# A decoder block on eight cores: key products out of the x phase, halo steps moved, another warm-up

## The chip, the cores and the metric

The program runs on the 8 cores of one Trainium2 chip. Every core runs the same instructions on its own 128 rows of the sequence, with no traffic between cores. The time is that of the slowest core, in device microseconds (us): 373.33 us in the median of 3 runs (372.14, 373.33 and 385.53). Cores 0 to 3 and 4 to 7 are on one die each.

Engines: PE (TensorE) multiplies matrices, DVE (VectorE) and ACT (ScalarE) work on elements, POOL (GpSimd) too, and SP issues most DMAs. A "pair" is two PSUM banks, 1024 float32 columns; there are four.

## The reference, cut to what matters

```
xn   = rms_norm(h, norm_mix_g)                   # h = x, (1024, 1024)
proj = xn @ w_in                                 # q k v iq ik iw ch cb cc gates
dots  = einsum('bqhd,bsd->bqhs', iq, ik)         # 8 index heads, one index key
score = einsum('bqhs,bqh->bqs', relu(dots), iw)  # causal mask
top_val, top_idx = top_k(score, 256)             # 256 keys for each query
logits over the chosen keys, softmax, times v    # 8 heads of 64
branch_a = attn @ w_attn_out
branch_c = (cb * causal_dwconv(cc * ch)) @ w_conv_out
h = h + (g_a * branch_a + g_c * branch_c) @ w_o
up = causal_dwconv(rms_norm(h, norm_ffn_g) @ w_up)
h = h + (silu(gt) * val) @ w_down
return rms_norm(h, norm_final_g)
```

Both convolutions look two rows back, so each core also computes two extra rows, the "halo", through the whole attention.

## The kernel before, in words

Every engine's instructions stand in one order written out by hand; `schedule()` lists PE's products in that order, and semaphores join the engines. Products with all 1024 tokens (`three`, L509 to L511) split both factors into a high and a low part and multiply three times; each is 128x128 by 128x512. The others are plain float32 (`chunk_product`, L519).

**Start.** PE multiplies ones by ones (L550) while the first bytes come in, sums the squares of its own rows (L555), and computes iq from four weight chunks (L519). Then x arrives in eight blocks: ACT rounds each into `xg_hi` (L882), DVE writes the rest into `xg_lo` (L1347) and counts `gained_lo`. For each block PE makes 6 matmuls for the index key (`"ik"`, L509 to L511), and for the first four blocks 6 more for the first key chunk (`("k", 0)`).

**Index scores.** When ik is out, ACT and DVE split it (`ik_hi` L898, `ik_lo` L1373 to L1377). PE then makes the dots of the eight index heads (L593, L595), with rests of key chunk 0 between some. ACT takes the relu (L936), DVE adds each head into the score (L1391).

**Keys.** PE computes key chunks 1, 2 and 3 (`all_tokens`), 16 steps of 3 matmuls each. Between their steps stand small products: `n0_bc` (the row norms, L613), `hdots` (halo dots, L619), `v7`, `hscore` (halo scores, L637) and `hcol` (halo scores turned into columns, L645). DVE makes `hs` from `hscore` (L1428 to L1430). ACT sends `hs` to DRAM and back to every partition as `s_bc` (L956, L958), and copies `hcol` into `s_col` (L963). With both, POOL (L1208 to L1213) and DVE (L1445 to L1449) rank the halo keys. POOL also scales key chunks 2 and 3 between its ranks, after ACT has copied them out of PSUM (`raw_keys`, L908); the pair of key chunk 3 is the one that the first convolution product needs.

**Top-k.** DVE finds 256 maxima of 1024 scores in 32 rounds of 8 (L1422, L1423), with other work between them. After round 22 it masks the halo logits `hl` (L1481, L1474), which frees their pair. PE makes `hl` (L699) after gates and convolution, then four weight chunks of v (448-wide matmuls, L509 to L511); the last pair of v is the pair of `hl`. The logits of the heads (L726, L728) come next, and DVE's first mask over them (L1474) needs the finished top-k.

**Rest.** Attention, `ao` (L519 with `at_f`), `wo`, the FFN and the final norm: PE works through them with nearly no wait.

Of the kernel before, what the change touches and what calls it, by code (L numbers as in the profile page):

```python
# [22 lines left out]
P = 128  # L23
# [4 lines left out]
NH = 8  # L28
HD = 64
# [7 lines left out]
HALF = 512  # L37
ROWS = S // CORES
NQ = ROWS + 2
# [17 lines left out]
C_KEY = [5, 6, 7, 8]  # L57
# [47 lines left out]
def schedule():  # L105

    o = ["osq"] + [("w", C_IQ + p) for p in range(HT - 1)] + ["iq", "ik", "iw", "iwt"]
    o += [("dots", h) for h in range(NH - 1)] + [("k", 0), ("dots", NH - 1), "n0_bc", "hdots", "v7", ("k", 1)]
    o += ["hscore", "hcol", ("k", 2), ("k", 3)]
    o += [("w", C_Q + p) for p in range(HT - 1)] + ["q"]  # L110
    for p in range(CT):
        o += [("w", C_CONV + 3 * p), ("w", C_CONV + 3 * p + 1), ("conv", p)]
    for j in range(DT // 2):
        o += [("w", C_GC + 2 * j), ("gc", j)]
    o += ["hmask"] + [("co", j) for j in range(DT // 2)] + ["hl"]
    o += [("w", C_V + n) for n in range(3)] + [("v", i) for i in range(ST // 2)] + ["hpt"]


    o += [("s", 0), ("s", 1), ("ga", 0), ("ga", 1)]
    after = {1: [("ga", 2)], 2: [("ga", 3)], 3: [("o", 0)], 4: [("ga", 4)], 5: [("o", 1), ("ga", 5)],  # L120
             7: [("o", 2), ("ga", 6), ("o", 3), ("ga", 7)]}
# [72 lines left out]
def build(nc, xT, gain_dram, wts, consts, cbias_dram, gfin_dram, xo_dram, xtok, iww_dram, out_dram, hs_dram):  # L194
    f32, f32r, bf16 = mybir.dt.float32, mybir.dt.float32r, mybir.dt.bfloat16
# [85 lines left out]
    at_f = own("at_f", [HT, NQ], f32, qf_at)  # L281
    mg_at = z[0]
    mg = own("mg", [DT, NQ])
    cv = own("cv", [CT, NQ], f32, mg_at)
    q_pad = own("q_pad", [HT, 2, NQ], f32r, mg_at)
    v7_f = own("v7_f", [ST, HD], f32, mg_at + 4 * CT * NQ)
# [39 lines left out]
    with ctx:  # L326
# [61 lines left out]
        def psum(name):  # L388
            return pair[PLACE[name][0]]
# [4 lines left out]
        def wait_low(eng, c):  # L394

            who = lo_engine(c)
            eng.wait_ge(w_lo_done[who], sum(i <= c and lo_engine(i) == who for i in SPLIT))
# [28 lines left out]

            return HALVES if d < 2 else [slice(0, S)]

        WARM_UP = 12
        EARLY_GATES = 5  # L430
        DVE_SUMS = (2, 3, 4)
        EARLY_KEYS = 4
        POOL_RANKS = 3


# [6 lines left out]
        HALVES = [slice(0, HALF), slice(HALF, S)]  # L442
# [51 lines left out]
        def _(pe):  # L494
# [41 lines left out]
            def first_products(name, c, k, gained=None):  # L536

                for n, cols in enumerate(HALVES):
                    if gained and n < len(input_steps(k)):

                        pe.wait_ge(gained_lo, gained + n)
                    last = three(psum(name)[:, cols], w_hi[SLOT[c]][:, k], w_lo[SLOT[c]][:, k], xg_hi[:, k, cols],
                                 xg_lo[:, k, cols], k == 0, k == DT - 1)
                if k == DT - 1:
                    ends(last, name)


            pe.wait_ge(ones_set, 1)
            for n in range(WARM_UP):
                T.matmul(psum("osq")[:, 0:P], ones[:], ones[:], start=True, stop=True)  # L550


            pe.wait_ge(own_squared, 1)
            for d in range(DT):
                last = T.matmul(psum("osq")[:, 0:NT], ones[:], sq_own[:, d], start=d == 0, stop=d == DT - 1)  # L555
            ends(last, "osq")

            def four_pairs(name, first_chunk, x):
                take(name)
# [10 lines left out]
            wait_low(pe, C_IK)  # L570
            for k in range(DT):
                first_products("ik", C_IK, k, sum(len(input_steps(d)) for d in range(k)) + 1)
                if k < EARLY_KEYS:
                    wait_low(pe, C_KEY[0])
                    first_products(("k", 0), C_KEY[0], k)
            take("iw")
            pe.wait_ge(iww_in, 16)
            for j in range(DT):
                last = T.matmul(psum("iw")[0:HQ, 0:NQ], iww[:, j], xg_own[:, j, OWN2], start=j == 0, stop=j == DT - 1)
            ends(last, "iw")  # L580
            first_products(("k", 0), C_KEY[0], EARLY_KEYS)

            take("iwt")
            pe.wait_ge(const_in, 16)
# [16 lines left out]
            for hh in range(NH):  # L601
                if hh == 2:
                    pe.wait_ge(v7_T_done, 1)
                index_dots(hh)
                if hh in (2, 4, 6):
                    first_products(("k", 0), C_KEY[0], EARLY_KEYS + hh // 2)

            def norm_and_halo_dots(step):
                if step == 5:
# [21 lines left out]
            def halo_scores(step):  # L631
                if step == 0:
                    take("hscore")
                    pe.wait_ge(relh_done, 1)
                    pe.wait_ge(wsel_done, 5)
                    for cols in HALVES:
                        last = T.matmul(psum("hscore")[0:2, cols], wsel_st[0:HR], relh[0:HR, cols], start=True,  # L637
                                        stop=True)
                    ends(last, "hscore")

                if step == 10:
                    take("hcol")
                    wait_evacuated(pe, "hscore")
                    for t in range(ST):
                        last = T.transpose(psum("hcol")[:, 2 * t:2 * t + 2], hs[0:2, t * P:(t + 1) * P],  # L645
                                           ident[0:2, 0:2])
                    ends(last, "hcol")

            all_tokens(("k", 2), C_KEY[2], halo_scores)
            all_tokens(("k", 3), C_KEY[3])  # L650


            pe.wait_ge(xo_done, 1)
# [494 lines left out]
        def _(pool):  # L1148
# [7 lines left out]
                    low[0] += 1  # L1156

            G.memset(ones[:], 1.0).then_inc(ones_set, 1)
            G.memset(iqb_st[:].bitcast(f32), 0.0).then_inc(blocks_zero, 1)

            def keys_lo(p):
# [136 lines left out]
        def _(dve):  # L1298
# [170 lines left out]
            topk_rounds(12, 22)  # L1469

            def masked_max(name, dst, src, mask, m):

# [10 lines left out]
            topk_rounds(22, 23)  # L1483
            dve.wait_ge(hexp_done, 1)
            step(hrecip_done, V.reciprocal(recips[0:HQ, NH:NH + 1], sums[0:HQ, NH:NH + 1]))
            topk_rounds(23, ROUNDS)
# [233 lines left out]
```

## Time and profile before

| what | us |
|---|---|
| median of 3 runs | 373.33 |
| profiled execution, its own time | 372.92 |
| its span on the slowest core (core 2) | 371.1 |
| spans of the eight cores | 365.1 to 371.1 |
| PE, DVE, ACT, POOL busy on core 2 | 351.5, 288.0, 155.6, 109.7 |

The span runs from a core's first to its last instruction. In a timeline row stand the start, the time the group took, engine, line, operation, output<-input, count, and in brackets how long the engine had been idle and what released it. PE and PEld overlap. Ends of matmuls are modelled, so PE's times are best read from start to start. "PEclk" is the granted TensorE clock: 1.00 is 2.4 GHz, 0.50 is 1.2 GHz.

### The profile page before, as it was taken

The numbers are of one execution on the slowest core, as the hardware profiler recorded it, in microseconds if no ns is written. First come the engines' busy times: TensorE is split into PE (matmuls) and PEld (weight loads), VectorE is DVE, ScalarE is ACT, GpSimd is POOL, SyncE is SP. The second block draws the span as 40 slices with busy tenths as digits, with TensorE's granted clock in tenths as the row PEclk, the third lists the DMA queues.
The fourth block names the chain that finished last, engine by engine and source line by source line (L and its number), as shares of the span: only waits on it lengthen the run. The fifth ranks groups of instructions, "written<-read, shape, count | busy, mean of one in ns | idle before, by whom it ended". The sixth has DMA issues, their size and how long they took to land.

```text
span 371.1 us, 6270 instructions; the slowest of 8 cores (365.1 to 371.1 us)
## 1 busy us (share of the span) xinstructions
PE 351.5 (95%) x2489; PEld 325.2 (88%) x2489; DVE 288.0 (78%) x513; ACT 155.6 (42%) x240; POOL 109.7 (30%) x94
## 2 busy tenths in 40 slices
PE   8599999979999999789999999999999999999993
PEld 8487778768999999679988999999999999999983
DVE  2658789999999999999917886312866888886974
ACT  3365973434473434050086985035012111235932
POOL 0000225419999827062073000013000432220000
PEclk9999999999999999969999999999999999999999
DMA  7999940357999973012238913699999999748911
GB/s 212 291 352 335 332 141 13 115 138 202 273 307 295 373 257 115 0 26 100 103 112 276 287 64 115 240 315 298 326 314 322 346 341 335 223 178 286 323 71 59
DMA packets 23249, 81.75 MB, mean 220 GB/s; under 512 B 2738, under 2 KB 3506, under 8 KB 23092
## 3 DMA queue, kind: packets, MB, share of 16 engines
q1 hardware_dynamic: 21888, 77.93, 63.9%
q10 hardware_dynamic: 1332, 3.42, 3.9%
q8 instruction: 20, 0.33, 0.4%
q14 instruction: 9, 0.07, 0.1%
HBM read 78.44 MB, written 0.53 MB: 213 GB/s over the span
## 4 chain that ended last, share of the span: by engine, by line
PE 56%; DVE 32%; DMA 4%; ACT 3%; issue 2%; SPq 1%; POOL 1%; DVEq 0%; ACTq 0%; POOLq 0%
PE pair L519 30%; DVE score L1423 8%; DVE top L1422 7%; PE pair L509 7%; PE pair L511 7%; PE pair L510 7%; DMA w_raw<-wts_dram 4%; DVE tie_out L1449 3%; DVE score L1391 2%; DVE rank_out L1445 2%; PE pair L750 2%; DVE rank_out L1447 1%; PE pair L737 1%; POOL v_st L1273 1%; DVE score L1413 1%
## 5 line engine op out<-in xcount | busy, mean ns | idle before, releaser
L519 PE MATMUL pair<-hg,w_raw 128*128 128x130 f32 x704 | 79.1, 274 | 0.0
L519 PEld LDWEIGHTS pair<-hg,w_raw 128*128 128x128 f32 x704 | 78.9, 190 | 0.0
L519 PE MATMUL pair<-xo,w_raw 128*128 128x130 f32 (+1 forms) x512 | 59.0, 276 | 0.6 <-ACT kf L908 0.4
L519 PEld LDWEIGHTS pair<-xo,w_raw 128*128 128x128 f32 x512 | 58.1, 191 | 1.3 <-ACT kf L908 0.6
L422 POOL TENSOR_TENSOR w_lo<-w_raw,w_hi 128x1024 fp32r<-128x1024 f32 x13 | 31.7, 2442 | 86.6 <-ACT w_hi L864 86.6
L1422 DVE MAX8 top<-score 128x8 f32<-128x1024 f32 x32 | 39.2, 1226 | 1.0
L1423 DVE MATCH_REPLACE8 score<-top,score 128x1024 f32<-128x1024 f32 x32 | 38.7, 1208 | 0.0
L864 ACT CAST w_hi<-w_raw 128x1024 fp32r<-128x1024 f32 x31 | 31.5, 1047 | 4.5 <-DMA w_raw<-wts_dram 4.4
L509 PE MATMUL pair<-xg,w_hi 128*128 128x512 f32 x80 | 31.8, 398 | 0.1
L511 PE MATMUL pair<-xg,w_lo 128*128 128x512 f32 x80 | 31.2, 390 | 0.0
L510 PE MATMUL pair<-xg,w_hi 128*128 128x512 f32 x80 | 31.2, 390 | 0.0
L1126 ACT ACTIVATE sg<-y 128x256 f32<-128x256 f32 x11 | 4.6, 417 | 57.6 <-DVE y L1595 57.6
L509 PE MATMUL pair<-w_hi,xg 128*128 128x448 f32 x64 | 24.6, 384 | 3.9 <-DVE negmax L1474 3.9
L510 PE MATMUL pair<-w_lo,xg 128*128 128x448 f32 x64 | 24.4, 382 | 0.0
L511 PE MATMUL pair<-w_hi,xg 128*128 128x448 f32 x64 | 24.3, 380 | 0.0
L1588 DVE TENSOR_SCALAR y<-upm,const 128x128 f32<-128x128 f32 x44 | 23.5, 576 | 0.8
L422 DVE TENSOR_TENSOR w_lo<-w_raw,w_hi 128x1024 fp32r<-128x1024 f32 x18 | 20.9, 1220 | 3.7 <-ACT w_hi L864 3.7
L509 PE MATMUL pair<-w_hi,u_hi 128*128 128x256 f32 (+1 forms) x66 | 21.1, 320 | 0.1
L511 PE MATMUL pair<-w_hi,u_lo 128*128 128x256 f32 (+1 forms) x66 | 21.1, 319 | 0.0
L510 PE MATMUL pair<-w_lo,u_hi 128*128 128x256 f32 (+1 forms) x66 | 20.9, 317 | 0.0
L509 PEld LDWEIGHTS pair<-xg,w_hi 128*128 128x128 f32 x80 | 15.0, 188 | 4.2 <-ACT rel L936 0.5
L1474 DVE CUSTOM_DVE_ANT_0 probs<-pair,score 128x1024 f32<-128x1024 f32 x8 | 9.7, 1222 | 10.6 <-PE pair L728 8.5
(250 smaller groups left out, 657.6 us busy)
## 6 DMA issues: line engine op xcount, KB each, us to landing
w_raw<-wts_dram SPq DMA_DIRECT2D x127, 512.0 KB, 7.2
x_in<-xT_dram SPq DMA_DIRECT2D x8, 512.0 KB, 17.7
x_tok<-xtok_dram SPq DMA_DIRECT2D x8, 512.0 KB, 9.9
k_st<-k_lo ACTq DMA_DIRECT2D x8, 256.0 KB, 8.0
s_bc<-hs_dram ACTq DMA_DIRECT2D x1, 1024.0 KB, 6.6
xo<-xo_dram SPq DMA_DIRECT2D x1, 528.0 KB, 4.2
x_res<-xo_dram SPq DMA_DIRECT2D x1, 528.0 KB, 6.7
cbias<-cbias_dram SPq DMA_DIRECT2D x1, 512.0 KB, 8.4
```

The lines of the kernel that those rows point to most:

```text
L422: who.tensor_tensor(w_lo[s][:], w_raw[s][:], w_hi[s][:].bitcast(f32), ALU.subtract).then_inc(w_lo_done[lo_engine(c)], 1)
L509: T.matmul(out, a_hi, b_hi, start=first, stop=False)
L510: T.matmul(out, a_hi, b_lo, start=False, stop=False)
L511: return T.matmul(out, a_lo, b_hi, start=False, stop=last)
L519: last = T.matmul(out, w_raw[s][:, first_block + k], x[:, k, cols], start=k == 0, stop=k == blocks - 1)
L750: last = T.matmul(psum(name)[:, a * HALF:a * HALF + 2 * NQ], v_st[:, t, 2 * p + a].rearrange("p x d -> p (x d)"), pt[:, p % 2, t, a].rearr ...
L864: A.copy(w_hi[SLOT[n]][:], w_raw[SLOT[n]][:]).then_inc(w_hi_done, 1)
L1422: step(topk_step, V.max(top8[:], score[:]))
L1423: step(topk_step, V.match_replace(score[:], top8[:], score[:], TAKEN))
L1449: V.scalar_tensor_tensor(tie_out[:, q], s_bc[:, q, a:b], mine, const[:, T_TRI:T_TRI + P], ALU.is_equal, ALU.mult, accum_out=parts[:, i, 2: ...
L1474: V.tensor_tensor_reduce(out=dst, in0=src, in1=mask, scale=-scale, scalar=3e38, op0=ALU.add, op1=ALU.min, accum_out=m).then_inc(freed(name ...
L1588: V.tensor_scalar(dst[:, m], src[:, m, 2:NQ], tap(m, 2), None, ALU.mult).then_inc(tap2_done, 1)
```

## The change

The six edits: (1) the warm-up is 10 products of ones in place of 12, then 16 matmuls on a new tile `warm` (128x512, set by POOL), and 6 more, 512 wide, behind the sum of squares; (2) no product of key chunk 0 while x arrives; (3) its eight steps stand one after iw and one after each of the index heads 0 to 6; (4) `hcol` moves from step 10 of key chunk 2 to step 3 of key chunk 3; (5) the halo mask on DVE moves from behind top-k round 22 to behind round 19; (6) the reciprocal that belonged behind round 23 stands behind round 20.

```
--- before.py
+++ after.py
@@ -106,7 +106,7 @@
 
     o = ["osq"] + [("w", C_IQ + p) for p in range(HT - 1)] + ["iq", "ik", "iw", "iwt"]
     o += [("dots", h) for h in range(NH - 1)] + [("k", 0), ("dots", NH - 1), "n0_bc", "hdots", "v7", ("k", 1)]
-    o += ["hscore", "hcol", ("k", 2), ("k", 3)]
+    o += ["hscore", ("k", 2), "hcol", ("k", 3)]
     o += [("w", C_Q + p) for p in range(HT - 1)] + ["q"]
     for p in range(CT):
         o += [("w", C_CONV + 3 * p), ("w", C_CONV + 3 * p + 1), ("conv", p)]
@@ -281,6 +281,7 @@
     at_f = own("at_f", [HT, NQ], f32, qf_at)
     mg_at = z[0]
     mg = own("mg", [DT, NQ])
+    warm = own("warm", [HALF], f32r, mg_at)
     cv = own("cv", [CT, NQ], f32, mg_at)
     q_pad = own("q_pad", [HT, 2, NQ], f32r, mg_at)
     v7_f = own("v7_f", [ST, HD], f32, mg_at + 4 * CT * NQ)
@@ -426,10 +427,9 @@
 
             return HALVES if d < 2 else [slice(0, S)]
 
-        WARM_UP = 12
+        WARM_UP = 10
         EARLY_GATES = 5
         DVE_SUMS = (2, 3, 4)
-        EARLY_KEYS = 4
         POOL_RANKS = 3
 
 
@@ -545,15 +545,22 @@
                     ends(last, name)
 
 
-            pe.wait_ge(ones_set, 1)
+            pe.wait_ge(ones_set, 2)
             for n in range(WARM_UP):
                 T.matmul(psum("osq")[:, 0:P], ones[:], ones[:], start=True, stop=True)
-
+            for n in range(4):
+                for k in range(2):
+                    T.matmul(psum("ik")[0:HD, 0:NQ], warm[:, 0:HD], warm[:, 0:NQ], start=True, stop=True)
+                for rows, a in ((slice(0, HD), 0), (slice(HD, P), HALF)):
+                    T.matmul(psum("ik")[:, a:a + NQ], warm[rows, 0:P], warm[rows, 0:NQ], start=True, stop=True)
 
             pe.wait_ge(own_squared, 1)
             for d in range(DT):
                 last = T.matmul(psum("osq")[:, 0:NT], ones[:], sq_own[:, d], start=d == 0, stop=d == DT - 1)
             ends(last, "osq")
+            for n in range(3):
+                for rows, cols in ((slice(0, HD), HALVES[0]), (slice(HD, P), HALVES[1])):
+                    T.matmul(psum("ik")[:, cols], warm[rows, 0:P], warm[rows], start=True, stop=True)
 
             def four_pairs(name, first_chunk, x):
                 take(name)
@@ -570,15 +577,13 @@
             wait_low(pe, C_IK)
             for k in range(DT):
                 first_products("ik", C_IK, k, sum(len(input_steps(d)) for d in range(k)) + 1)
-                if k < EARLY_KEYS:
-                    wait_low(pe, C_KEY[0])
-                    first_products(("k", 0), C_KEY[0], k)
             take("iw")
             pe.wait_ge(iww_in, 16)
             for j in range(DT):
                 last = T.matmul(psum("iw")[0:HQ, 0:NQ], iww[:, j], xg_own[:, j, OWN2], start=j == 0, stop=j == DT - 1)
             ends(last, "iw")
-            first_products(("k", 0), C_KEY[0], EARLY_KEYS)
+            wait_low(pe, C_KEY[0])
+            first_products(("k", 0), C_KEY[0], 0)
 
             take("iwt")
             pe.wait_ge(const_in, 16)
@@ -602,8 +607,8 @@
                 if hh == 2:
                     pe.wait_ge(v7_T_done, 1)
                 index_dots(hh)
-                if hh in (2, 4, 6):
-                    first_products(("k", 0), C_KEY[0], EARLY_KEYS + hh // 2)
+                if hh < NH - 1:
+                    first_products(("k", 0), C_KEY[0], hh + 1)
 
             def norm_and_halo_dots(step):
                 if step == 5:
@@ -638,7 +643,8 @@
                                         stop=True)
                     ends(last, "hscore")
 
-                if step == 10:
+            def halo_columns(step):
+                if step == 3:
                     take("hcol")
                     wait_evacuated(pe, "hscore")
                     for t in range(ST):
@@ -647,7 +653,7 @@
                     ends(last, "hcol")
 
             all_tokens(("k", 2), C_KEY[2], halo_scores)
-            all_tokens(("k", 3), C_KEY[3])
+            all_tokens(("k", 3), C_KEY[3], halo_columns)
 
 
             pe.wait_ge(xo_done, 1)
@@ -1156,6 +1162,7 @@
                     low[0] += 1
 
             G.memset(ones[:], 1.0).then_inc(ones_set, 1)
+            G.memset(warm[:].bitcast(f32), 1.0).then_inc(ones_set, 1)
             G.memset(iqb_st[:].bitcast(f32), 0.0).then_inc(blocks_zero, 1)
 
             def keys_lo(p):
@@ -1466,7 +1473,7 @@
             for a, rows in enumerate((slice(0, HD), slice(HD, P))):
                 V.tensor_copy(diagonal[rows, a::2, LOW_ROW:LOW_ROW + HQ:NH],
                               q_lo[rows, :, 0:2]).then_inc(q_blocks_done, 1)
-            topk_rounds(12, 22)
+            topk_rounds(12, 19)
 
             def masked_max(name, dst, src, mask, m):
 
@@ -1480,10 +1487,10 @@
 
             step(hmask_done, V.tensor_tensor(hmask[0:HQ], hmask[0:HQ], psum("hl")[LOW_ROW:LOW_ROW + HQ], ALU.add))
             masked_max("hl", hp[0:HQ], psum("hl")[0:HQ], hmask[0:HQ], negmax[0:HQ, NH:NH + 1])
-            topk_rounds(22, 23)
+            topk_rounds(19, 20)
             dve.wait_ge(hexp_done, 1)
             step(hrecip_done, V.reciprocal(recips[0:HQ, NH:NH + 1], sums[0:HQ, NH:NH + 1]))
-            topk_rounds(23, ROUNDS)
+            topk_rounds(20, ROUNDS)
 
             step(topk_step, V.tensor_scalar(score[:], score[:], UNCHOSEN, MASKED, ALU.is_gt, ALU.mult))
             V.tensor_tensor(score[:], score[:], cbias[:], ALU.add).then_inc(mask_done, 1)
```

PE's products while x arrives, each 6 rows one step of one x block; pair1 holds ik and pair2 key chunk 0. Before:

```order
16 L509 MATMUL pair1<-xg_91,w_hi163968_89 128x512 [waits gained_lo]
17 L510 MATMUL pair1<-xg_91,w_hi163968_89 128x512
18 L511 MATMUL pair1<-xg_91,w_lo163968_77 128x512
19 L509 MATMUL pair2<-xg_91,w_hi172160_90 128x512 [waits w_lo_done_dve]
20 L510 MATMUL pair2<-xg_91,w_hi172160_90 128x512
21 L511 MATMUL pair2<-xg_91,w_lo172160_78 128x512
22 L509 MATMUL pair2<-xg_91,w_hi172160_90 128x512
23 L510 MATMUL pair2<-xg_91,w_hi172160_90 128x512
24 L511 MATMUL pair2<-xg_91,w_lo172160_78 128x512
25 L509 MATMUL pair1<-xg_91,w_hi163968_89 128x512 [waits gained_lo]
```

And in the change:

```order
25 L509 MATMUL pair1<-xg_91,w_hi163968_89 128x512 [waits gained_lo]
26 L510 MATMUL pair1<-xg_91,w_hi163968_89 128x512
27 L511 MATMUL pair1<-xg_91,w_lo163968_77 128x512
28 L509 MATMUL pair1<-xg_91,w_hi163968_89 128x512 [waits gained_lo]
29 L510 MATMUL pair1<-xg_91,w_hi163968_89 128x512
30 L511 MATMUL pair1<-xg_91,w_lo163968_77 128x512
```

The second half of one block is now followed by the next block at once; nothing stands between two waits for x.

PE at `hcol` (the products of `const` and `hs`), in key chunk 2 (pair2) before:

```order
221 L509 MATMUL pair2<-xg_91,w_hi155776_88 128x512
222 L510 MATMUL pair2<-xg_91,w_hi155776_88 128x512
223 L511 MATMUL pair2<-xg_91,w_lo155776_76 128x512
224 L645 MATMUL pair0<-const_145,hs_96 128x2 [waits evacuated3,evacuated0]
225 L645 MATMUL pair0<-const_145,hs_96 128x2 x7
226 L509 MATMUL pair2<-xg_91,w_hi155776_88 128x512
```

and in key chunk 3 (pair1) in the change:

```order
257 L509 MATMUL pair1<-xg_91,w_hi163968_89 128x512
258 L510 MATMUL pair1<-xg_91,w_hi163968_89 128x512
259 L511 MATMUL pair1<-xg_91,w_lo163968_77 128x512
260 L651 MATMUL pair0<-const_146,hs_96 128x2 [waits evacuated3,evacuated0]
261 L651 MATMUL pair0<-const_146,hs_96 128x2 x7
262 L509 MATMUL pair1<-xg_91,w_hi163968_89 128x512
```

The eight small products and their wait for `hs` (evacuated3) stand nine steps of three matmuls later. DVE's order differs in edits (5) and (6) alone, ACT's and SP's not at all; POOL has one memset more.

## Rows read from the trace of the kernel before

**Rows 1.** Spans: core, us from first to last instruction, mean granted clock.

```profile
core 1: 365.1 us, clock 0.996
...
core 2: 371.1 us, clock 0.988
...
core 3: 370.5 us, clock 0.990
```

**Rows 2.** Waits of PE, core 2: waiter <- releaser: us, times, longest.

```profile
PE pair L509 <- DVE negmax L1474: 3.9, 1, 3.9
...
PE pair L645 <- DVE hs L1430: 1.9, 1, 1.9
...
PE pair L637 <- DVE kf L1385: 0.6, 1, 0.6
```

**Rows 3.** Timeline of PE, core 2, from halo columns to `ao`.

```profile
76.39 0.62 PE L645 MATMUL pair<-const,hs 2*128 2x2 f32 x8 [1.88 <-DVE hs L1430]
...
99.78 36.16 PE L519 MATMUL pair<-xo,w_raw 128*128 128x132 f32 x320 [0.43 <-ACT kf L908]
...
143.74 3.97 PE L699 MATMUL pair<-k_st,qb 128*128 128x512 f32 x16
...
158.86 0.74 PE L509 MATMUL pair<-w_hi,xg 128*128 128x448 f32 x1 [3.87 <-DVE negmax L1474]
...
232.30 7.40 PE L519 MATMUL pair<-at_f,w_raw 128*128 128x130 f32 x64 [0.43 <-DVE at_f L1517]
```

**Rows 4.** Windows, core 2: each engine busy (x count), clock, DMA, GB/s.

```profile
8.00:20.00 12.00, 7.61 (x64) 7.03 (x63) 6.25 (x10) 3.73 (x5) 0.00 (x0) 1.00 0.97 293
...
160.00:162.00 2.00, 2.00 (x6) 1.76 (x6) 1.93 (x4) 2.00 (x4) 0.91 (x1) 0.50 0.00 0
```

**Rows 5.** Timeline of PE, core 1: first convolution product, `ao`.

```profile
99.69 5.55 PE L519 MATMUL pair<-xo,w_raw 128*128 128x132 f32 x47 [0.92 <-ACT kf L908]
...
226.49 7.40 PE L519 MATMUL pair<-at_f,w_raw 128*128 128x130 f32 x64 [0.43 <-DVE at_f L1517]
```

**Rows 6.** Windows, core 0, behind its `hcol`.

```profile
78.00:80.00 2.00, 2.00 (x6) 1.58 (x5) 1.93 (x4) 0.00 (x0) 0.00 (x0) 0.50 0.04 16
```

**Rows 7.** Timeline of PE, core 2, from the start to key chunk 1.

```profile
0.98 4.42 PE L550 MATMUL pair<-ones 128*128 128x128 f32 x24 [0.98 <-POOL ones L1158]
...
20.23 0.47 PE L509 MATMUL pair<-xg,w_hi 128*128 128x512 f32 x1
...
36.83 1.95 PE L579 MATMUL pair<-xg_own,iww 128*16 128x130 f32 x16
...
40.44 0.73 PE L593 MATMUL pair<-ik_hi,iq_st 128*128 128x512 f32 x2
...
52.67 0.50 PE L509 MATMUL pair<-xg,w_hi 128*128 128x512 f32 x1
```

**Rows 8.** Timeline of DVE, core 2.

```profile
30.14 3.68 DVE L1347 SCALAR_TENSOR_TENSOR xg<-x_in,gain,xg 128x1024 fp32r<-128x1024 f32 x3
...
37.97 1.22 DVE L1373 TENSOR_TENSOR ik_lo<-pair,ik_hi 64x1024 fp32r<-64x1024 f32 x1 [0.68 <-ACT ik_hi L898]
...
62.45 3.30 DVE L1413 TENSOR_TENSOR score<-score,cbias 128x1024 f32<-128x1024 f32 x1
...
153.76 1.23 DVE L1422 MAX8 top<-score 128x8 f32<-128x1024 f32 x1
...
156.34 1.21 DVE L1481 TENSOR_TENSOR hmask<-hmask,pair 16x1024 f32<-16x1024 f32 x1
...
195.20 1.23 DVE L1474 CUSTOM_DVE_ANT_0 probs<-pair,score 128x1024 f32<-128x1024 f32 x1 [8.49 <-PE pair L728]
```

**Rows 9.** Timeline of POOL, core 3: its first rank.

```profile
87.38 2.85 POOL L1209 TENSOR_SCALAR compared<-s_bc,s_col 128x1024 bf16<-128x1024 f32 x1 [1.59 <-DMA s_bc<-hs_dram]
```

**Rows 10.** Timeline of ACT, core 3: key chunk 3 copied out.

```profile
102.37 1.01 ACT L908 COPY kf<-pair 128x1024 f32<-128x1024 f32 x1 [2.35 <-issue]
```

**Rows 11.** Timeline of PE, core 3: the first convolution product.

```profile
103.44 37.83 PE L519 MATMUL pair<-xo,w_raw 128*128 128x132 f32 x320 [3.16 <-ACT kf L908]
```

More of the change, by code:

```diff
@@ L108, in schedule @@
     o += [("dots", h) for h in range(NH - 1)] + [("k", 0), ("dots", NH - 1), "n0_bc", "hdots", "v7", ("k", 1)]
-    o += ["hscore", "hcol", ("k", 2), ("k", 3)]
+    o += ["hscore", ("k", 2), "hcol", ("k", 3)]
     o += [("w", C_Q + p) for p in range(HT - 1)] + ["q"]
@@ L283, in build @@
     mg = own("mg", [DT, NQ])
+    warm = own("warm", [HALF], f32r, mg_at)
     cv = own("cv", [CT, NQ], f32, mg_at)
@@ L427, in input_steps @@
             return HALVES if d < 2 else [slice(0, S)]
-        WARM_UP = 12
+        WARM_UP = 10
         EARLY_GATES = 5
         DVE_SUMS = (2, 3, 4)
-        EARLY_KEYS = 4
         POOL_RANKS = 3
@@ L545, in first_products @@
                     ends(last, name)
-            pe.wait_ge(ones_set, 1)
+            pe.wait_ge(ones_set, 2)
             for n in range(WARM_UP):
                 T.matmul(psum("osq")[:, 0:P], ones[:], ones[:], start=True, stop=True)
+            for n in range(4):
+                for k in range(2):
+                    T.matmul(psum("ik")[0:HD, 0:NQ], warm[:, 0:HD], warm[:, 0:NQ], start=True, stop=True)
+                for rows, a in ((slice(0, HD), 0), (slice(HD, P), HALF)):
+                    T.matmul(psum("ik")[:, a:a + NQ], warm[rows, 0:P], warm[rows, 0:NQ], start=True, stop=True)
             pe.wait_ge(own_squared, 1)
@@ L556, in _ @@
             ends(last, "osq")
+            for n in range(3):
+                for rows, cols in ((slice(0, HD), HALVES[0]), (slice(HD, P), HALVES[1])):
+                    T.matmul(psum("ik")[:, cols], warm[rows, 0:P], warm[rows], start=True, stop=True)
             def four_pairs(name, first_chunk, x):
@@ L572, in _ @@
                 first_products("ik", C_IK, k, sum(len(input_steps(d)) for d in range(k)) + 1)
-                if k < EARLY_KEYS:
-                    wait_low(pe, C_KEY[0])
-                    first_products(("k", 0), C_KEY[0], k)
             take("iw")
@@ L580, in _ @@
             ends(last, "iw")
-            first_products(("k", 0), C_KEY[0], EARLY_KEYS)
+            wait_low(pe, C_KEY[0])
+            first_products(("k", 0), C_KEY[0], 0)
             take("iwt")
@@ L604, in _ @@
                 index_dots(hh)
-                if hh in (2, 4, 6):
-                    first_products(("k", 0), C_KEY[0], EARLY_KEYS + hh // 2)
+                if hh < NH - 1:
+                    first_products(("k", 0), C_KEY[0], hh + 1)
             def norm_and_halo_dots(step):
@@ L639, in halo_scores, with halo_columns @@
                     ends(last, "hscore")
-                if step == 10:
+            def halo_columns(step):
+                if step == 3:
                     take("hcol")
@@ L649, in _ @@
             all_tokens(("k", 2), C_KEY[2], halo_scores)
-            all_tokens(("k", 3), C_KEY[3])
+            all_tokens(("k", 3), C_KEY[3], halo_columns)
             pe.wait_ge(xo_done, 1)
@@ L1158, in _ @@
             G.memset(ones[:], 1.0).then_inc(ones_set, 1)
+            G.memset(warm[:].bitcast(f32), 1.0).then_inc(ones_set, 1)
             G.memset(iqb_st[:].bitcast(f32), 0.0).then_inc(blocks_zero, 1)
@@ L1468, in _ @@
                               q_lo[rows, :, 0:2]).then_inc(q_blocks_done, 1)
-            topk_rounds(12, 22)
+            topk_rounds(12, 19)
             def masked_max(name, dst, src, mask, m):
@@ L1482, in _ @@
             masked_max("hl", hp[0:HQ], psum("hl")[0:HQ], hmask[0:HQ], negmax[0:HQ, NH:NH + 1])
-            topk_rounds(22, 23)
+            topk_rounds(19, 20)
             dve.wait_ge(hexp_done, 1)
             step(hrecip_done, V.reciprocal(recips[0:HQ, NH:NH + 1], sums[0:HQ, NH:NH + 1]))
-            topk_rounds(23, ROUNDS)
+            topk_rounds(20, ROUNDS)
             step(topk_step, V.tensor_scalar(score[:], score[:], UNCHOSEN, MASKED, ALU.is_gt, ALU.mult))
```

## The prediction

> **What bounds the kernel now.** First the spans: 365.1 us on core 1, 371.1 on core 2 [rows 1]. The time is that of the slowest core, so the question is what cores 2 and 3 lose that core 1 doesn't. Then the waits of PE, which is busy 95% of the span: on core 2 it waits 3.9 us for the halo maximum (`negmax`) and 1.9 for `hs` [rows 2]. The timeline of PE shows these as the idle time ahead of the first v product that needs the pair of `hl`, and ahead of `hcol` [rows 3]. The 3.87 us cost more than themselves: behind them core 2 multiplies at a granted clock of 0.50, 1.2 GHz [rows 4]. From the first convolution product to `ao`, core 2 takes 232.30 - 99.78 = 132.5 us and core 1, without that wait, 226.49 - 99.69 = 126.8 [rows 3, 5]. So the stall costs 5.7 us. Behind `ao` core 1 takes 365.1 - 226.49 = 138.6 us [rows 1, 5]. Core 0 shows the clock at 0.50 behind its `hcol`, too [rows 6].
>
> The profiled execution took 372.92 us for a span of 371.1; 1.8 us lie around it. It is 0.4 under the median of 373.33.
>
> **The change, part by part, on core 2.**
>
> *Warm-up.* Ones: 24 passes in 4.42 us before [rows 7], 0.184 each, so 20 take 3.7. The memset of `warm` comes ahead of all of them; it is not in the trace. Between nothing and 0.5 us: I take 0.4. The 16 products of 130 columns cost between 0.9 us (130/512 of 0.23, the step of a 512-wide one below) and 2.9 (0.184 each); the six wide ones 1.4 at 0.23, or 2.8 at half the clock. PE had 7.61 of 12 us busy from 8 to 20, since it waits for weight chunks there [rows 4], so there are 4.4 us of cover and I book nothing. Without that cover it would be 1 to 3 us later at iq. The extra work reaches no other engine but through the norm of the own rows, by 0 to 2 us, ahead of x.
>
> *x phase.* From 20.23 to 36.83 PE makes 72 split products without a gap [rows 7]: 0.231 us each, 1.38 for a step of six. Four of the twelve steps are key chunk 0. Without them PE waits for x: DVE's last three parts end at 31.37, 32.60 and 33.82 [rows 8], and three steps of 1.38 from 31.37 end at 35.5. So ik comes 1.3 us earlier and 5.5 us of PE work is put off. Of the 1.3 us, DVE can use the 0.68 that it was idle ahead of `ik_lo` [rows 8], as it is busy with a row of x until then. The dots start at 40.44 - 0.7 = 39.8. What PE has to do before that, iw with 1.95 and one key step with 1.38 behind 35.5, ends at 38.8: covered.
>
> *Dots.* From the first dots to key chunk 1 it took 52.67 - 40.44 = 12.23 us with three key steps between [rows 7]. Now there are seven: 12.23 + 4 x 1.38 = 17.8. Key chunk 1 starts at 57.5, 4.9 later.
>
> *hcol.* It waited for `hs` until 76.39 and would have been free at 74.5 [rows 3]. Key chunk 2 waited 0.56 us for DVE ahead of `hscore` [rows 2], which it does no longer when 4.9 late. Nine steps of 0.69 later, `hcol` comes at 74.5 + 4.9 - 0.6 + 6.2 = 85.0, and `hs` is long there. Both waits, 2.4 us, are gone. This holds if `hs` stays where it is, at 76.3. DVE's last score needs the last dots, now ending near 57.3; a relu and an addition of 1.2 us each bring it to 59.8. Then DVE wants the norms: step 5 of key chunk 1 is at 57.5 + 5 x 0.69 = 61.0, and with eight transposes and ACT's copy, about 1 us each, DVE scales the score at 63.1. Before, that stood one operation of 1.2 us ahead of 62.45 [rows 8], at 61.2: up to 1.9 us later. Against that, the addition of the causal bias at 62.45 took 3.30 us beside POOL's work on `relh`, where an operation of 1024 columns takes 1.21 or 1.22 alone [rows 8]; `relh` now comes later. I book nothing, between -2 and +2.
>
> The Trainium skill (GPSIMD Engine Reference, Specifications) says that POOL shares its SBUF interfaces with VectorE and is in the way of DVE instructions with two SBUF inputs. By that rule the bias addition gets the 2.1 us back and DVE comes out even; without it DVE and `hs` would be 1.9 late.
>
> *Who waits for hcol.* ACT's `s_col` and then the ranks. On core 3 POOL's first rank waited for the copy of `hs` until 87.38 [rows 9], and `hcol`, 0.9 us later there than on core 2, ends with its 0.62 us and ACT's small copy at about 86.8. It is hidden, but by half a microsecond only. ACT's copy of key chunk 3 stands behind two ranks and ended at 103.38 on core 3 [rows 10], where PE had waited 3.16 us for it [rows 11].
>
> *PE at the convolution.* Core 2 was ready at 99.35 [rows 3]; now 99.35 + 4.9 - 2.4 = 101.8. Core 3 was ready at 100.28 [rows 11] and is so at 102.7. Its 3.16 us shrink to 0.7 or less; the 0.7 is taken as hidden, as the weights that wait for key chunk 2 are now asked for some 4 us later, behind the copy of `hs`.
>
> *Halo mask.* A top-k round takes 156.34 - 153.76 = 2.58 us [rows 8]. DVE comes to the mask at 156.34 - 7.75 = 148.6. `hl` ends at 143.74 + 3.97 + 2.0 (the later convolution) = 149.7 [rows 3], so the pair is free near 152.3, and PE wants it at 154.99 + 2.0 = 157.0. The wait of 3.87 us and the low clock go. Three more rounds now stand behind the mask: DVE ended the top-k at 186.7, 30.4 us behind the start of the mask; now at 149.7 + 30.4 + 7.7 = 187.8. The logits that it masks next were out at 195.20 [rows 8] and are now at 195.20 - 5.7 + 2.0 = 191.5. Covered by 3.7 us. Moving the reciprocal costs nothing: it stands behind one round, 2.58 us, and ACT's exponential is shorter than that.
>
> **The sum.** Slowest is core 3: PE ready at 102.7, then 126.8 to `ao` and 138.6 to the end, as on core 1: 368.1 us of span, 369.9 with what lies around it. Core 2 gets 101.8 + 126.8 + 138.6 = 367.2. So the loss in front (2.5 us) is the price and the stall at the halo maximum (5.7) the gain, on core 2; core 3 pays with its wait for key chunk 3. Against 372.92 this is 3.0 us or 0.8% less.
>
> **Rivals.**
>
> *Key chunk 3 holds PE longer.* `hcol` comes after the copy of `hs`, POOL's ranks start later, and with them ACT's copy of key chunk 3. For it: the margin of half a microsecond, and that core 3 had its wait of 3.16 us from this chain. Against: PE itself is 2.5 us later. If the chain is 1 to 2.5 us late, PE starts the convolution at 104.4 to 105.9 in place of 102.7: 371.6 to 373.1 us. Chance 0.15.
>
> *The clock falls while x arrives: slower.* PE is then busy in eight bursts of 1.38 us with a wait behind each. Core 0's clock fell behind a stall of only 1.9 us [rows 6]. A step at 1.2 GHz takes 2.76 us. If six of the eight steps run so, ik ends at 20.23 + 6 x 2.76 + 2 x 1.38 = 39.6, 4.1 later than 35.5; the dots lose 4.1 less the 0.6 of DVE, 3.5, and with 369.9 + 3.5 = 373.4 the change is slower than before. It decides from 3.0 us on. Against: from 8 to 20 PE was busy 63% of the time in bursts of 2 us, and the clock stayed at 1.00 [rows 4]; the 22 products of the warm-up stand ahead. Chance 0.10; of one short fall of the clock, with a cost under 2 us, another 0.10.
>
> The Trainium skill (TensorE: Matmul & The Clock Gate, HAM oscillation) describes a kernel that waits for an operand between short bursts of matmuls and begins each burst at the low clock. If that holds here, all eight steps run so.
>
> *DVE ends the top-k too late.* It comes to the mask 1.1 us before `hl` is out and has 3.7 us to spare behind it. The bias addition shows what meeting POOL costs, 2.1 us [rows 8]. Two more such meetings are covered, each further one counts in full: 371 to 373. Chance 0.05.
>
> *All of it and more.* No core waits, and no clock falls anywhere: all cores end like core 1, which loses 0.4 us by the change, 365.5 + 1.8 = 367.3. Chance 0.15.
>
> **How the numbers follow.** Forecast, 368.5 to 371.3: 0.45, with 369.9 as the likeliest. The range of 8 in 10 goes down to the last rival with a microsecond below it, 366.3, and up through the first three to 373.2. A measurement of this kernel tells 2% from no change, 7.5 us. Faster by that is under 365.9: 0.04, since not even core 1 before was there. Slower by that is over 380.8, only if the clock falls more than once: 0.02. Within: 0.94.
>
> **What would show it.** In the new trace: no idle time of PE ahead of `hcol` and ahead of the v product (else the halo part is wrong); gaps ahead of the ik steps and a clock of 1.00 from 20 to 36 (else the second rival); the first dots near 39.8, key chunk 1 near 57.5, the convolution near 102 on every core, with under 1 us of wait for key chunk 3 (else the first rival); DVE idle ahead of the first mask of the logits (else the third). The forecast is wrong as a whole if `ao` on the slowest core starts later than 231.

## The result, and the profile after

The changed kernel takes 369.98 us (median of 5, 369.41 to 389.86) where the kernel before, run beside it, takes 376.69 (372.14 to 385.89). The ratio is 0.989, with an interval of 0.984 to 0.994: about 1% faster, inside the 2% that count as no change. The median of before moves by several us between series (376.7, 374.3 and 373.4 in three of them), so ratios say more than differences. In some executions a die or a pair of cores runs at a granted clock of 0.81 for most of the span, whatever the kernel; ratios leave those executions out, and a variant that has no other is told by the spans of its cores at full clock.

The profiled execution of the changed kernel took 370.23 us. Its spans by core, with the granted clock, against [rows 1]:

```profile
core 1: 367.6 us, clock 0.991
core 2: 368.4 us, clock 0.997
core 3: 366.3 us, clock 0.994
...
core 5: 367.8 us, clock 0.987
```

The slowest core needs 2.7 us less, and the best one needs more: core 1 went from 365.1 to 367.6. These are one execution of each kernel; a core's span moves by a microsecond or two from one to the next. The cores, 6.0 us apart before (365.1 to 371.1), are now 2.7 apart (365.7 to 368.4). The waits of PE on core 2, against [rows 2]:

```profile
PE pair L509 <- DVE xg L1354: 2.6, 3, 1.0
PE pair L550 <- POOL warm L1165: 1.4, 1, 1.4
PE pair L519 <- ACT v_st L1055: 1.3, 1, 1.3
PE pair L519 <- ACT kf L914: 0.9, 1, 0.9
```

The waits for `negmax` and `hs` are gone. In their place stand three for x; the wait for the copy of key chunk 3 (`kf`) grew from 0.4 to 0.9 us, and the one for `v_st`, v as ACT and POOL prepare it for PE, from 0.2 to 1.3. PE's timeline, against [rows 3, 7], with the waits in brackets:

```profile
1.44 4.63 PE L550 MATMUL pair<-ones 128*128 128x128 f32 x20 [1.44 <-POOL warm L1165]
...
25.94 0.50 PE L509 MATMUL pair<-xg,w_hi 128*128 128x512 f32 x1 [1.00 <-DVE xg L1354]
...
32.23 0.50 PE L509 MATMUL pair<-xg,w_hi 128*128 128x512 f32 x1 [0.93 <-DVE xg L1354]
...
36.55 1.95 PE L583 MATMUL pair<-xg_own,iww 128*16 128x130 f32 x16
...
84.40 0.66 PE L651 MATMUL pair<-const,hs 2*128 2x2 f32 x8
...
102.18 36.16 PE L519 MATMUL pair<-xo,w_raw 128*128 128x132 f32 x320 [0.91 <-ACT kf L914]
...
229.12 7.40 PE L519 MATMUL pair<-at_f,w_raw 128*128 128x130 f32 x64 [0.43 <-DVE at_f L1524]
```

`hcol` (L651) is without a bracket, 8.0 us later than before. DVE and POOL on core 2, against [rows 8], columns as there:

```profile
60.01 2.22 DVE L1412 TENSOR_TENSOR wsel<-iw_T,const 16x2 f32<-16x2 f32 x1
...
64.14 1.23 DVE L1420 TENSOR_TENSOR score<-score,cbias 128x1024 f32<-128x1024 f32 x1
...
150.24 1.21 DVE L1488 TENSOR_TENSOR hmask<-hmask,pair 16x1024 f32<-16x1024 f32 x1 [3.98 <-PE pair L705]
...
187.47 2.06 DVE L1496 TENSOR_TENSOR score<-score,cbias 128x1024 f32<-128x1024 f32 x1
190.89 1.23 DVE L1481 CUSTOM_DVE_ANT_0 probs<-pair,score 128x1024 f32<-128x1024 f32 x1 [1.36 <-PE pair L734]
```

```profile
59.59 2.62 POOL L423 TENSOR_TENSOR w_lo<-w_raw,w_hi 128x1024 fp32r<-128x1024 f32 x1 [6.58 <-ACT w_hi L870]
```

The bias addition is back to 1.23 us, but `wsel`, an operation on 16x2 elements that takes 0.15 in the kernel before, takes 2.22: it began 0.4 us behind POOL's `w_lo` and ended where that ended, at 62.2. DVE now waits 3.98 us for `hl` at the mask, and the first mask of the logits comes only 1.36 us behind DVE's last work.

### The profile page after: what moved, and what is told of

Its sections match the earlier page's. It is cut to its first block, busy times and chain, and to the rows that moved or that the text cites. A ratio compares the mean times of both kernels' runs of the same rounds, so it can differ in the third digit from the quotient of the medians.

```text
span 368.4 us, 6307 instructions; the slowest of 8 cores (365.7 to 368.4 us)
## 1 busy us (share of the span) xinstructions
PE 355.0 (96%) x2507; PEld 327.9 (89%) x2507; DVE 282.6 (77%) x513; ACT 156.2 (42%) x240; POOL 111.1 (30%) x95
## 4 chain that ended last, share of the span: by engine, by line
PE 73%; DMA 8%; DVE 6%; POOL 5%; ACT 3%; issue 2%; SPq 1%; ACTq 0%; DVEq 0%; POOLq 0%
PE pair L519 42%; PE pair L509 8%; PE pair L511 8%; PE pair L510 8%; DMA x_in<-xT_dram 5%; DMA s_bc<-hs_dram 3%; PE pair L756 2%; POOL compared L1216 2%; POOL v_st L1280 2%; PE pair L598 1%; PE pair L705 1%; PE pair L600 1%; PE pair L743 1%; DVE xg L1354 1%; SPq L452 1%
## 5 line engine op out<-in xcount | busy, mean ns | idle before, releaser
L509 PE MATMUL pair<-w_hi,xg 128*128 128x448 f32 x64 | 23.4, 365 | 0.0
L510 PE MATMUL pair<-w_lo,xg 128*128 128x448 f32 x64 | 23.4, 365 | 0.0
L511 PE MATMUL pair<-w_hi,xg 128*128 128x448 f32 x64 | 23.4, 365 | 0.0
L511 PEld LDWEIGHTS pair<-xg,w_lo 128*128 128x128 f32 x80 | 15.0, 188 | 3.3
```

Of the source, the lines that this page charges most:

```text
L509: T.matmul(out, a_hi, b_hi, start=first, stop=False)
L510: T.matmul(out, a_hi, b_lo, start=False, stop=False)
L511: return T.matmul(out, a_lo, b_hi, start=False, stop=last)
```

## Experiments

### One part at a time

**The mask alone.** The kernel before with the two lines of top-k rounds of the change:

```
-            topk_rounds(12, 22)
+            topk_rounds(12, 19)
...
-            topk_rounds(22, 23)
+            topk_rounds(19, 20)
...
-            topk_rounds(23, ROUNDS)
+            topk_rounds(20, ROUNDS)
```

> The kernel before with only the halo mask moved three top-k rounds forward. My theory: the wait of PE for the halo maximum and the low clock behind it go on every core, all else stays; no core waits ahead of the v product. The slowest core is then one that waits for key chunk 3 at the first convolution product, or for hs: slowest span 368 to 370.5 us, time 370 to 372. Rival: the gain comes from the earlier part (key products, halo columns); then this kernel keeps a time of 372 to 373.5 because another core is slowest by nearly as much.

Measured: 371.81 us, ratio 0.995 (0.990 to 0.999). No core waits for `negmax`; all wait 1.9 us for `hs`. The slowest core is now one held by `kf`: core 1 (370.1 us) waits 1.8 us for it and core 0 2.2. So the mask alone is worth about half of the gain (0.5% of 1.1%), though the intervals touch.

**The mask back.** The changed kernel with rounds 22 and 23 instead of 19 and 20:

> The changed kernel with the halo mask put back behind round 22. My theory: DVE comes to the mask at 152 to 157 us and frees the pair of hl up to 2.5 us later, PE wants it at 157: most cores don't wait, the worst wait up to 2 us, since the front of PE is 2 us later than before; time 370 to 372. Rival (the mask alone is the gain): the stall of 2.5 to 3.9 us with a low clock behind it comes back on several cores, time 373 or more.

Measured: 368.94 us, ratio 0.987 (0.982 to 0.993), spans 364.5 to 367.3, and no wait for `negmax` on any core. That is under both expectations (370 to 372, or 373 and more). What removed half the loss in the kernel before is not needed once the other parts are in. The wait for `v_st` hints at what it costs: PE waits 1.1 to 1.3 us for it on all eight cores with the mask three rounds forward (changed kernel, and mask alone), and 0.2 to 1.3 on seven cores here. Some cores wait as long with the mask behind round 22, too (1.4 us on core 6 of the kernel before), so it costs at most this. On core 2 the last addition of the top-k meets POOL's work for `v_st` in the changed kernel and takes 2.06 us; here it takes

```profile
179.95 1.23 DVE L1496 TENSOR_TENSOR score<-score,cbias 128x1024 f32<-128x1024 f32 x1
```

**The halo columns back.** The changed kernel with `hcol` at step 10 of key chunk 2:

```
-    o += ["hscore", ("k", 2), "hcol", ("k", 3)]
+    o += ["hscore", "hcol", ("k", 2), ("k", 3)]
...
-            def halo_columns(step):
-                if step == 3:
+                if step == 10:
```

> The changed kernel with the halo columns back at step 10 of key chunk 2. They then come to PE near 78.2 us, and hs is ready near 76: my theory is that PE does not wait there at all, as the keys put off already make it late enough, and the time is that of the changed kernel within 0.5 us, with ACT's small copy of the columns sooner but the ranks still waiting for the copy of hs. Rival: the place of the columns is what removed the wait; then PE waits 1 to 2 us at them, with the clock at 0.50 behind it on some cores, and the time is 1.5 to 3 us longer.

Measured: 368.77 us, ratio 0.988 (0.982 to 0.992). No core waits for `hs`, though `hcol` starts at 76.3 to 77.8, where before it had waited until 75.6 to 78.7. With the key order changed, PE is late enough and `hs` early enough (its last addition of 1.9 us begins at 72 to 73.3, before at 73.2 to 76.2). This move isn't needed either.

**Early keys again.** The changed kernel with four steps of key chunk 0 back in the x phase and the old mix of dots and keys (`EARLY_KEYS = 4`, steps behind dots 2, 4 and 6):

> The changed kernel with four steps of key chunk 0 back in the x phase and three between the dots, as before the change; halo columns, mask and warm-up as changed. My theory: PE starts key chunk 1 about 4.5 us sooner, has the halo columns 4.5 us sooner, and stands at the first convolution product near 97.5, where it now waits 2 to 4 us for ACT's copy of key chunk 3 on most cores: what the front gains is lost there, time 368.5 to 371 with waits for key chunk 3. Rival: the copy comes sooner too, and then all 2.4 us of the removed waits show: 366 to 368.

Measured: 392.73 us, cores at full clock 366.3 to 373.5. The wait at the convolution stands ahead of any 0.81 in this trace; core 3:

```profile
PE pair L520 <- ACT kf L917: 4.6, 1, 4.6
```

All eight cores wait for `kf`, 2.4 to 4.6 us, and none for `hs`. The bias addition takes 3.3 us on all. So moving `hcol` without the keys only moves the wait to the next thing that the same chain produces. Whether the new warm-up has a part in it is seen without it, that is, from the kernel before with mask and `hcol` moved alone:

> The kernel before with mask and halo columns moved, and nothing else: key products in the x phase and the old warm-up. It differs by the warm-up alone from the kernel with early keys and the new warm-up, which gave 392.7, four of its cores at a granted clock of 0.81 from about 113 on, behind a wait of 2.4 to 4.6 us for kf at the convolution. Theory A (the wait moves from the halo columns to kf whatever the warm-up, and the low clock behind it hangs on that wait): kf waits of 2 to 4.5 us on all cores, cbias 3.3 us; 372 to 375 where no core falls to 0.81, 388 to 395 where some do. Theory B (the low clock hangs on the new warm-up together with early keys): 370 to 374 in all executions, no core under 0.97.

Measured: 376.21 us with a slowest core of 374.3 (theory A had said 372 to 375), and cores at full clock of up to 372.6 to 374.7. Its four cores at full clock wait 2.3 to 5.1 us for `kf`. The wait comes without the new warm-up, as theory A said. The granted clock of 0.81 came with either warm-up, against theory B.

### The key order alone, and the warm-up

**The kernel before with the key order of the change, and nothing else:**

```
-                if k < EARLY_KEYS:
-                    wait_low(pe, C_KEY[0])
-                    first_products(("k", 0), C_KEY[0], k)
...
-                if hh in (2, 4, 6):
-                    first_products(("k", 0), C_KEY[0], EARLY_KEYS + hh // 2)
+                if hh < NH - 1:
+                    first_products(("k", 0), C_KEY[0], hh + 1)
```

> The kernel before with one part of the change: no key products while x arrives, one step per head of the dots. Warm-up, mask and halo columns are as before. Theory A (the key order carries the gain): cbias addition 1.2 us instead of 3.3, hs addition 1.9 instead of 2.15, the hs addition begins 1 to 2 us earlier than before, no wait for hs at the halo columns, none over 1 us for kf at the convolution, mask at 151 to 153 on DVE without a wait of PE for negmax over 1 us; 369 to 371, ratio 0.985 to 0.99. Theory B (the gain is shared: each of the four parts removes a wait that the others leave): the waits for hs (1.9 us) or for negmax (2.5 to 3.9 us) remain on some core, 371 to 373.

Measured: the slowest core at full clock took 367.9 to 368.8 us, against 370.7 to 376.1 for before in the same series. A second series:

> The kernel before with the key order alone, timed again, since no execution of the first run had all its cores at one clock; on the cores at full clock it showed spans of 364.6 to 368.8 us. Theory A (the key order carries the whole gain): slowest core 367.6 to 368.8, 369.3 to 370.8 in all, the same as the changed kernel, against 372 to 377 for before. Theory B (parts are shared): 371 to 373.

Measured: 369.46 us (368.96 to 370.65), ratio 0.992 (0.989 to 0.995). The time is theory A's: within the noise that of the whole change (0.989), though the interval of the mask alone (0.990 to 0.999) touches it as well. By the ratios it is about 0.8% of 1.1%. `iw` starts at 34.7 to 35.6 us where it was 36.1 to 39.1 before; the waits for `hs` are gone and those for `kf` are at most 0.4 us. The bias addition takes 1.2 us on all eight cores, and `hcol` starts without a wait; core 2:

```profile
62.66 1.23 DVE L1409 TENSOR_TENSOR score<-score,cbias 128x1024 f32<-128x1024 f32 x1
```

```profile
76.80 0.65 PE L641 MATMUL pair<-const,hs 2*128 2x2 f32 x8
```

What theory A had wrong: a wait for `negmax` of 1.4 to 2.2 us stays on four cores (it had said none over 1 us). Core 1, the slowest:

```profile
PE pair L508 <- DVE negmax L1470: 2.2, 1, 2.2
```

**Key order and new warm-up, without the two moves.** The changed kernel with both earlier edits (mask back, `hcol` back):

> The changed kernel with mask and halo columns both back where they were, so that the key order and the new warm-up are left of the change. Each of the two moves, taken back alone, gave 368.8 to 368.9. Theory A (neither does anything once the keys are moved): 368.5 to 370, the same as the changed kernel's or up to 1 us less, no wait of PE for hs or negmax over 0.5 us. Theory B (each covers the other's absence: one of the two has to be there): PE waits 1 to 2 us at the halo columns or 2 to 4 at the v product on some core, 370.5 to 373.

Measured: the slowest core at full clock took 367.6 to 368.7 us. A second series:

> The key order and the new warm-up without the two moves, timed again for the same reason; its cores at full clock showed 364.9 to 368.7 us. Theory A: 369 to 370.5, no different from the key order alone. Theory B (the new warm-up is worth something): 1 us or more less than the key order alone.

Measured: 370.02 us, ratio 0.993 (0.990 to 0.996), waits for `negmax` of 1.4 to 2.2 us on four cores. The new warm-up adds nothing, as theory A of this series says. Of the first one, theory A has the time right and the waits wrong (it had said none over 0.5 us): one of the two moves is needed to remove the wait for `negmax`, but that is not seen clear of noise in the time. The five variants with the new key order that have a ratio lie from 0.987 to 0.993, with intervals that overlap each other and that of the changed kernel; none can be called better or worse than it.

**The old warm-up in the changed kernel** (12 products on the ones, none on the constant tile):

> The changed kernel with the old warm-up: 12 products on the ones instead of 10, no products on the constant tile before and behind osq. Theory A (the new warm-up does nothing that reaches the end): the key order alone keeps the x phase as it is; the times stay within 1 us of the changed kernel's, 369 to 371, the iw products still begin at 35.4 to 37.5, kf waits stay under 1 us. Theory B (the warm products keep the clock up so that the iq products, which run without a gap from 14.4, are at full clock): without them the clock falls somewhere between 8 and 20 on most cores, iw starts 1 to 3 us later, and the whole DVE chain with it; 371 to 374.

Measured: 369.91 us in one execution at full clock. A second series:

> The changed kernel with the old warm-up, timed again for the same reason; its cores at full clock showed 365.5 to 369.2 us, and its one undisturbed execution 369.9. Theory A (the warm-up reaches nothing): 369 to 371, the same as the changed kernel. Theory B (the warm products keep the clock up in the x phase): low clock before 20 us on more cores than in the changed kernel and iw 1 us later or more, 371 to 374.

Measured: 369.68 us, ratio 0.991 (0.988 to 0.994), spans 364.8 to 367.2. The clock fell for some microseconds between 12 and 28 us on four cores, and in the changed kernel between 18 and 28 on five. `iw` starts at 34.6 to 35.6 us, against 35.4 to 37.5 in the changed kernel; but it starts at 35.3 to 37.0 in the first series of this same kernel and at 34.5 to 36.1 with keys and new warm-up, so this difference is not the warm-up's. No use of the warm products is seen, neither in the clock nor in the time.

### What makes DVE late

The bias addition takes 3.3 us on every core of before. It begins 0.2 us after a subtraction of POOL with two inputs has begun and ends 1.1 us behind its end. Both are on core 2, the addition being in [rows 8] and POOL's row

```profile
62.26 2.41 POOL L1177 TENSOR_TENSOR relh<-rel,relh 16x1024 fp32r<-16x1024 f32 x1 [2.93 <-ACT relh L951]
```

To test this, POOL's instruction was given one input in the kernel before; the low part of `relh` is then left out of the halo scores:

```
-            G.tensor_tensor(relh[second], rel[second, 0], relh[second].bitcast(f32),
-                            ALU.subtract).then_inc(relh_done, 1)
+            G.tensor_scalar(relh[second], rel[second, 0], 1.0, None, ALU.mult).then_inc(relh_done, 1)
```

> The kernel before with one instruction of POOL replaced: the subtraction that gives the low part of relh (16x1024, two inputs, 2.40 us from 62.26 on core 2) is a multiplication by one of rel alone, so that the low part is left out of the halo scores. On all eight cores of before the cbias addition of DVE begins 0.2 us behind that subtraction, takes 3.3 us, and ends 1.1 us behind its end. Theory A (an addition of DVE with two inputs in SBUF stands still while POOL works on one of two inputs, and not beside one of a single input): the cbias addition takes 1.2 us, the hs addition begins 2.1 us earlier (71.7 to 73 rather than 73.2 to 76.2), the wait of 1.9 us at the halo columns goes, PE is at the convolution up to 1.9 us earlier unless kf holds it; 369 to 373 for the slowest core, about 1.5 less than before. Theory B (POOL's length counts, not its inputs): still 3.3 us, wait 1.9, nothing changes.

Measured: 372.24 us, ratio 0.997 (0.993 to 1.001). Core 2:

```profile
64.56 1.94 DVE L1412 TENSOR_TENSOR score<-score,cbias 128x1024 f32<-128x1024 f32 x1
```

```profile
64.39 2.77 POOL L1177 TENSOR_SCALAR relh<-rel 16x1024 fp32r<-16x1024 f32 x1 [2.95 <-ACT relh L951]
```

Between the two theories: the addition takes 1.94 us instead of 3.3 on all cores, not 1.2, and ends before POOL's instruction does. PE waits 1.3 us for `hs` instead of 1.9 (A had said none), and four cores wait 2.5 to 3.7 us for `negmax`, where three did before. So at this place two inputs on POOL hold DVE up fully, one input partly. Freeing DVE by 1.4 us here brings at most about 1 us, and the interval includes no gain. It does not remove the wait for `hs`: this meeting is a part of it, and the key order also changes when PE comes to `hcol`.

The wait for `negmax` goes with a second meeting of this kind, which the traces of all kernels show. DVE does ten additions for ties among its ranks, 128x128 with two inputs from SBUF, 0.34 us each. Four POOL instructions with two inputs fall into the same stretch. Before, core 2, DVE and POOL:

```profile
102.08 2.20 DVE L1449 SCALAR_TENSOR_TENSOR tie_out<-s_bc,s_col,const 128x128 bf16<-128x128 f32 x1
...
105.54 0.34 DVE L1449 SCALAR_TENSOR_TENSOR tie_out<-s_bc,s_col,const 128x128 bf16<-128x128 f32 x1
```

```profile
101.77 2.36 POOL L1186 TENSOR_TENSOR kf<-kf,rrms_bc 128x1024 f32<-128x1024 f32 x1
...
104.74 2.52 POOL L1209 TENSOR_SCALAR compared<-s_bc,s_col 128x896 bf16<-128x896 f32 x1
```

The addition at 102.08 ends 0.15 us behind POOL's (104.13); the one at 105.54 runs beside POOL's comparison of a single input and takes its 0.34. The groups of all ten, busy and mean ns behind the bar, before and after on core 2:

```profile
L1449 DVE SCALAR_TENSOR_TENSOR tie_out<-s_bc,s_col,const 128x128 bf16<-128x128 f32 x10 | 10.6, 1061 | 0.0
```

```profile
L1456 DVE SCALAR_TENSOR_TENSOR tie_out<-s_bc,s_col,const 128x128 bf16<-128x128 f32 x10 | 8.0, 796 | 0.0
```

Four of the ten met POOL there before, three after: 2.6 us. Over the cores at full clock of all kernels whose mask stands behind round 22 (before, mask back, one input, and the four runs of the key order with the old halo part; 48 cores), the mean is over 1050 ns on 18, and exactly those 18 wait for `negmax`, 1.3 to 3.9 us; the other 30, at 754 to 896 ns, don't. With the keys changed and `hcol` late (changed kernel, mask back, old warm-up; 28 cores) it is always the smaller number; with `hcol` early it is the larger one on 14 of 32. So with the keys changed the fourth meeting is absent wherever `hcol` is late, and the early mask makes it harmless: each covers for the other, and without both, 11 of 24 cores wait 1.3 to 2.2 us. Late `hcol` alone does not do it: with early keys and late `hcol`, cores 2 and 6, at full clock, have a mean of 1059 and 1057 ns. No run here moved POOL's work by itself to make the fourth meeting come and go, so its part in the wait, and that the order of `hcol` sets the phase, are read from the traces, not tested.

The Trainium skill (SBUF — State Buffer, 🔬 SBUF: two separate sides) calls this an exclusive lock: a DVE instruction with two SBUF inputs and a GpSimd instruction that reads SBUF take turns, whichever starts first runs to its end. By that rule the traces agree where POOL has two inputs (3.3 = 2.2 of waiting + 1.1 of work; 2.20; 2.22 for `wsel`). They differ where it has one: 1.94 us beside `relh`, and 0.34, undisturbed, beside the comparisons. The measurement decides.

## Why the prediction came out

The forecast was 369.9 us, range 366.3 to 373.2; measured 369.98. As a ratio to the profiled execution before, it was 0.992, and 0.989 was measured. It rests on more steps right than wrong, but also on errors that cancel; that it fits to 0.1 us is luck.

- *Warm-up, nothing at the end*: right. The products on the ones begin 0.46 us later, as booked (0.4). Taking it out changed nothing (369.68).
- *x phase, 35.5 for `iw` on core 2*: measured 36.55, from 36.83, 0.3 us earlier instead of 1.3. DVE was later with its last parts of x. Over all cores the start went from 37.1 to 36.1 in the mean, 1.0 earlier.
- *The clock falls while x arrives (rival, 0.10 and 0.10)*: it fell, on five cores, between 18 and 28 us, but behind the wait of iq for a weight chunk (3.55 us on core 5, then 0.52 from 20 to 22), and not in the bursts of ik: on core 2 the clock is 1.00 from 24 to 36 with PE busy 9.4 of 12 us. Core 5, where it fell longest, came to `iw` last, at 37.5. The kernel that the Trainium skill describes (TensorE: Matmul & The Clock Gate, HAM oscillation) stands still for several microseconds between its bursts; here the waits between the bursts of ik were at most 1.1 us, and on core 2 the clock stayed at 1.00 through all of them. The prediction had carried the description over to waits that are much shorter.
- *Dots at 39.8, key chunk 1 at 57.5*: 40.2 and 57.3.
- *Both waits at the halo columns gone, `hcol` at 85.0*: gone, 84.4. But the move of `hcol` was not what did it; the key order alone does.
- *DVE booked at nothing between two effects of 1.9*: the score was scaled at 62.9 (63.1 said), the bias addition took 1.23, the last addition of `hs` began at 73.80 after 73.93. The sum was right, and by the rule of the Trainium skill (GPSIMD Engine Reference, 1. Specifications) too, which the trace bears out here. What was not seen is that `wsel` meets POOL now. It is covered: ACT's copy of the norms ends at 62.85, so DVE could not have gone on earlier.
- *Copy of key chunk 3 hidden*: nearly; 0.91 us on core 2, none on core 3, where 0.7 was feared.
- *PE at the convolution, 101.8 and 102.7 on cores 2 and 3*: 102.2 and about 100.7 (an estimate: `hl` at 144.69 on core 3 less the 43.95 us that lie between the two on core 2). The slowest core was taken to be core 3 and is core 2. This is the step that failed most, by 2.0 us, and it is hidden in the total: from 102.18 on core 2 to `ao` it took 126.9 (126.8 said) and from there 139.3 (138.6 said).
- *Mask*: the stall and the low clock behind it are gone, and core 2 gained the 5.6 us that were booked as 5.7 (132.5 to 126.9). What the prediction put down to the mask move is not needed for it in the changed kernel: there the stall stays away with the mask back, too, and the fourth meeting at the ties is gone. The wait at `v_st`, 1.3 us on core 2 where it was 0.2, had no term.
- *Cover of 3.7 us behind the top-k*: 1.36. DVE came to the mask at 146.3 (148.6 said, one meeting less), and waited there until 150.24 (149.7), and two more meetings with POOL at the last operations (2.06 for 1.22, 1.03 for 0.69) took 1.2. The third rival had put two such meetings under the cover; so it was.

Where did the gain go that the stall promised (5.6 us on core 2, 2.7 in the span)? 2.4 us of it into the front: PE does the same work without the early steps that had filled the wait for x, and comes to the convolution at 102.2 instead of 99.8. The rest, 0.5, lies behind `ao`. Core 1, which had no stall at `negmax`, only pays in these two executions: 365.1 to 367.6, where 0.4 us had been booked.

## What to carry to other kernels

When a wait has been removed by moving the waiting work, look at what the same producer hands over next: `hcol` moved alone turned 1.9 us of waiting for `hs` into 2.3 to 5.1 for `kf`. When several small moves are made together, take each one back before keeping all: here one of four carried most of the gain, two covered for each other at one wait, and no effect of the fourth was seen. And a wait that shows on three cores of eight in the same program can point to two engines that meet or don't: compare the mean duration of the same instruction across cores.

## What the runs showed of the hardware

- An instruction of DVE with two inputs in SBUF that starts within a POOL instruction with two inputs ends only behind it: 0.15 us behind for 128x128, 1.1 for 128x1024, and even 16x2 took 2.22 us in place of 0.15. POOL's own time moves too: `w_lo`, always of one size, takes from 2.35 to 3.09 us on core 2 of the kernel before. That DVE is what holds it up there is not shown.
- Beside a POOL instruction of one input, DVE's addition took 1.94 instead of 1.22 us in one place and lost nothing in another. What sets the two apart stays open.
- With early keys, a wait of PE of 2.4 to 4.6 us at the convolution was followed by a granted clock of 0.50 for some microseconds on six cores; on cores 2 and 6, with 2.5 and 2.4 us, the clock stayed at 1.00. Four of the six were at 0.81 from about 113 to 270 us. With the key order alone, cores 2 to 5 of its first trace show 0.81 already from 60 to 80 us, ahead of the convolution, so this wait is not shown to be the cause of the 0.81.
